# Query heads of a differential attention: ScalarE's copies ahead of the next block's exponentials, weight splits moved a step

## The edit

Nothing is computed differently. The streams of the three engines are reordered inside a head:

- TensorE: two of the three squares go ahead of `values`, the third behind them (step 3) or behind `weigh` (step 1); the first cache scores go behind `values`.
- ScalarE: in steps 3 to 7 the exponentials of the next block go behind the copies; two of three logarithms go ahead of `out`; the sample exponential of step 6 goes behind the exponentials of block 7; tanh and the table preload go to the end of their steps.
- VectorE: `low("z", i)` goes from step 1 to step 2, `low("q", i+2)` from step 3 to step 4, behind the minima of block 5.

```diff
--- before.py
+++ after.py
@@ -1700,9 +1700,9 @@
                         pe.wait_ge(s_wl[name], i + 1)
                     products(nc, psP[:, u % 2, 0:THIRD], lambda a, k: W[name][a][:, k, :], lambda b, k: thirds(Y[b][:, k, :])[j]).then_inc(s_pmm, 1)
 
-                def squares(kind, i):
+                def squares(kind, i, parts=range(3)):
                     pe.wait_ge(s_sq, R_AT[kind, i])
-                    for j in range(3):
+                    for j in parts:
                         u = P_AT[f"S{kind.upper()}{j}", i]
                         bank_free(pe, u)
                         nc.tensor.matmul(psP[:, u % 2, 0:THIRD], bones if kind == "q" else ones[:], thirds(sr[:])[j], start=True, stop=True).then_inc(s_pmm, 1)
@@ -1807,10 +1807,10 @@
                             select(i - 1)
                         if t < 3 and not last:
                             project("q", i + 1, t)
-                        if t == 3:
-                            cache_scores(i, 0)
-                            if not last:
-                                squares("q", i + 1)
+                        if t == 1 and i:
+                            squares("o", i - 1, (0, 1))
+                        if t == 3 and not last:
+                            squares("q", i + 1, (0, 1))
                         if t == 4:
                             turn_cache(i, 6)
                             turn_cache(i, 7)
@@ -1823,9 +1823,13 @@
                             values(i, t - 1)
                         elif i:
                             values(i - 1, NT - 1)
+                        if t == 3:
+                            if not last:
+                                squares("q", i + 1, (2,))
+                            cache_scores(i, 0)
                         weigh(i, t, 0)
                         if t == 1 and i:
-                            squares("o", i - 1)
+                            squares("o", i - 1, (2,))
                         if 1 <= t < 4:
                             turn_cache(i, 2 * t - 2)
                             turn_cache(i, 2 * t - 1)
@@ -1906,8 +1910,8 @@
                         act.wait_ge(s_g1, i)
                     A_(sr[:], g[:, i % 2, :], ACT.Square).then_inc(s_sq, 1)
 
-                def log(kind, i):
-                    for j in range(3):
+                def log(kind, i, parts=range(3)):
+                    for j in parts:
                         b = arrived(f"S{kind.upper()}{j}", i)
                         A_(thirds(sr[:])[j], psP[:, b, 0:THIRD], ACT.Ln, scale=1.0 if kind == "q" else 1.0 / DE,
                            bias=(eps64 if kind == "q" else K["eps"])[:, 0:1]).then_inc(s_pev, 1)
@@ -1940,21 +1944,24 @@
                     act.wait_ge(s_sel, i + 1)
                     A_(g[:, i % 2, TP:T], psO[:, 2 * P:2 * P + TS], ACT.Copy).then_inc(s_soev, 1)
 
+                def next_exps(i, t, last):
+                    if t + 1 < NT:
+                        exps(i, t + 1)
+                    elif not last:
+                        exps(i + 1, 0)
+
                 def head(i, last):
                     for t in range(NT):
-                        if t == 6:
-                            act.wait_ge(s_min, S_AT[i, "NS"] + 1)
-                            A_(SS[:], SS[:], ACT.Exp, scale=-1.0, bias=snm[:, 1:2], accum_out=ssum[:]).then_inc(s_sexp, 1)
-                        if t + 1 < NT:
-                            exps(i, t + 1)
-                        elif not last:
-                            exps(i + 1, 0)
+                        if t < 3:
+                            next_exps(i, t, last)
                         if t == 0 and i:
                             sample_out(i - 1)
                         if t < 3 and not last:
                             copy_q(i + 1, t)
+                        if t == 1 and i:
+                            log("o", i - 1, (0, 1))
                         if t == 3 and not last:
-                            log("q", i + 1)
+                            log("q", i + 1, (0, 1))
                         if t == 4:
                             copy_cache(i, 6)
                             copy_cache(i, 7)
@@ -1967,9 +1974,16 @@
                         elif i:
                             out(i - 1, NT - 1)
                             square_o(i - 1)
+                        if t == 3 and not last:
+                            log("q", i + 1, (2,))
                         copies(i, t, 0)
                         if t == 1 and i:
-                            log("o", i - 1)
+                            log("o", i - 1, (2,))
+                        if t >= 3:
+                            next_exps(i, t, last)
+                        if t == 6:
+                            act.wait_ge(s_min, S_AT[i, "NS"] + 1)
+                            A_(SS[:], SS[:], ACT.Exp, scale=-1.0, bias=snm[:, 1:2], accum_out=ssum[:]).then_inc(s_sexp, 1)
                         if 1 <= t < 4:
                             copy_cache(i, 2 * t - 2)
                             copy_cache(i, 2 * t - 1)
@@ -1983,15 +1997,15 @@
                             rstd_of("q", i + 1)
                             if i + 2 < HB:
                                 high("q", i + 2)
-                        if 4 <= t < 7:
-                            tanh_z(i, t - 4)
-                        if t == 6:
-                            act.preload_act_table_set(LN_EXP)
                         if t == 7:
                             u = arrived("SPV", i)
                             A_(OS, psP[:, u, 0:2 * DE], ACT.Copy).then_inc(s_pev, 1)
                         for r in range(1, WG[t]):
                             copies(i, t, r)
+                        if 4 <= t < 7:
+                            tanh_z(i, t - 4)
+                        if t == 6:
+                            act.preload_act_table_set(LN_EXP)
 
                 act.preload_act_table_set(LN_EXP)
                 high("q", 0)
@@ -2088,10 +2102,10 @@
                             mins(i, t + 1)
                         elif not last:
                             mins(i + 1, 0)
-                        if t == 1:
+                        if t == 2:
                             low("z", i)
-                        if t == 2 and i:
-                            gate_o(i - 1)
+                            if i:
+                                gate_o(i - 1)
                         if t == 3:
                             u = S_AT[i, "CS0"]
                             dve.wait_ge(s_smm, u + 1)
@@ -2099,7 +2113,7 @@
                                 dve.wait_ge(s_wps, W_AT[i - 1, "WS"] + 1)
                             dve.wait_ge(s_sbias, i + 1)
                             V.tensor_tensor(SS[:, 0:PAST], psS[:, u % 4, :], sbias[:, 0:PAST], ALU.add).then_inc(s_min, 1)
-                        if t == 3 and i + 2 < HB:
+                        if t == 4 and i + 2 < HB:
                             low("q", i + 2)
                         if t == 4 and not last:
                             norm_q(i + 1)
```

## The computation

```python
q, z = jnp.split(h @ w_in, [QB], axis=-1)              # h: modulated RMS norm of the residual
q = rms_norm(q.reshape(b_, t_, H_B, 2, DQK_B), g_q)    # 8 heads, two components of 64
s = einsum('bqhcd,bkhcd->bhcqk', q, k) * DQK_B ** -0.5 - slopes * dist     # causal, ALiBi
p = softmax(s); w = p[:, :, 0] - lam * p[:, :, 1]
o = einsum('bhqk,bkhe->bqhe', w, v)                    # prompt: 1024 keys; sample: 512 cached + 4 new
o = rms_norm(o, g_sub) * (1.0 - lam_init)
out = (o * jax.nn.silu(z)) @ w_out
y = x + gate * out
```

## Baseline

| | |
|---|---|
| median of 3 runs | 1857.61 us (1856.74 to 1878.01) |
| profiled execution | 1861.03 us, its span 1859.2 us |
| busy: TensorE, VectorE, ScalarE, GpSimd | 1612.4, 807.5, 692.1, 218.8 us |
| query heads, first scores to the last squares | 1136.7 to 1741.1 us of the span |
| output projection | from 1746.7 us |

### One profiled run, no edit

One profiled execution on the slowest core, in us unless ns is written; L12 is line 12 of the kernel. 1 busy time (PEld: TensorE's weight loads), 2 busy tenths in 40 slices (PEclk: granted clock), 3 DMA queues, 4 the chain that ended last, 5 costly groups with the idle time before them and its releaser, 6 DMA issues. The chain is left out here.

```text
span 1859.2 us, 31332 instructions
## 1 busy us (share of the span) xinstructions
PE 1612.4 (87%) x10531; PEld 1425.8 (77%) x10531; DVE 807.5 (43%) x1510; ACT 692.1 (37%) x1254; POOL 218.8 (12%) x359
## 2 busy tenths in 40 slices
PE   6899999999999995995999947688897887988798
PEld 3389889989989994985999946477686776765698
DVE  5617526535734744335121125344435454465421
ACT  2533125123314313114333234454545545455511
POOL 0010101000100010000000002121322223123000
PEclk8999879979978996998999978898999999999899
DMA  8621233122224024332133242323333223232343
GB/s 296 217 88 47 59 105 91 46 71 93 69 60 126 23 72 150 93 128 81 47 116 93 70 130 62 116 81 86 91 95 100 83 83 98 79 90 94 109 127 93
DMA packets 148139, 179.21 MB, mean 96 GB/s; under 512 B 14002, under 2 KB 121169, under 8 KB 148026
## 3 DMA queue, kind: packets, MB, share of 16 engines
q1 hardware_dynamic: 115610, 99.55, 16.9%
q0 software_dynamic: 21472, 65.07, 11.9%
q10 hardware_dynamic: 10944, 12.98, 2.0%
HBM read 139.84 MB, written 37.70 MB: 95 GB/s over the span
## 5 line engine op out<-in xcount | busy, mean ns | idle before, releaser
L1686 POOL DMA_DIRECT2D B<-in_cache_v x256 | 137.8, 538 | 436.3 <-issue 436.3
L1122 PE MATMUL op_ps<-op_G_high,op_w_high 128*128 128x352 f32 x384 | 127.4, 332 | 28.4 <-DVE op_G_low L1194 24.4
L1925 ACT ACTIVATE at_S<-at_S,at_nmx 128x256 f32<-128x256 f32 (+7 forms) x128 | 98.2, 768 | 119.5 <-DVE at_nmx L2054 118.7
L632 PE MATMUL gl_psP<-Hh,gl_w_high 128*128 128x352 f32 x384 | 131.0, 341 | 3.6 <-ACT gl_qT L815 2.1
L2054 DVE CUSTOM_DVE_ANT_0 at_S<-at_psS,at_bias 128x512 f32<-128x512 f32 (+3 forms) x128 | 70.4, 588 | 144.5 <-PE at_psS L1721 144.2
L632 PE MATMUL gl_psP<-Hl,gl_w_high 128*128 128x352 f32 x384 | 128.3, 334 | 0.0
L632 PE MATMUL gl_psP<-Hh,gl_w_low 128*128 128x352 f32 x384 | 127.9, 333 | 0.0
L1122 PE MATMUL op_ps<-op_G_low,op_w_high 128*128 128x352 f32 x384 | 125.5, 327 | 0.0
L1122 PE MATMUL op_ps<-op_G_high,op_w_low 128*128 128x352 f32 x384 | 125.4, 327 | 0.0
L1122 PEld LDWEIGHTS op_ps<-op_G_high,op_w_high 128*128 128x128 f32 x384 | 74.1, 193 | 30.2 <-DVE op_G_low L1194 25.4
L711 PEld LDWEIGHTS gl_psP<-cT,gl_wm 128*128 128x128 f32 x640 | 92.5, 230 | 2.9 <-issue 2.6
(11 more groups left out here) (309 smaller groups left out, 4025.1 us busy)
## 6 DMA issues: line engine op xcount, KB each, us to landing
B<-in_cache_k SPq DMA_DIRECT2D x256, 64.0 KB, 1.9
B<-in_cache_v POOLq DMA_DIRECT2D x256, 64.0 KB, 2.2
w<-in_w_in_a POOLq DMA_DIRECT2D x24, 512.0 KB, 5.4
gl_wm<-in_ada_w_b POOLq DMA_DIRECT2D x24, 512.0 KB, 4.6
gl_wm<-in_ada_w_kv POOLq DMA_DIRECT2D x16, 512.0 KB, 5.8
w<-in_w_in_b POOLq DMA_DIRECT2D x16, 512.0 KB, 5.7
su_w<-in_ada_w_a POOLq DMA_DIRECT2D x6, 1024.0 KB, 8.2
su_w<-in_ada_w_a SPq DMA_DIRECT2D x6, 1024.0 KB, 8.8
```

The lines of the kernel that those rows point to most:

```text
L632: mm = nc.tensor.matmul(out, stationary(a, k), moving(b, k), start=(k == 0 and n == 0), stop=(k == KC - 1 and n == 2))
L1122: mm = nc.tensor.matmul(ps[:, u % 2, 0:THIRD], ws[:, b, k, :], thirds(gs[:, k, :])[j], start=(k == 0 and n == 0), stop=(k == KC - 1 and n ...
L1686: pool.dma_start(vc[:, bass.ds(n, 1), :], A["cache_v"][bass.ds(page, 1), :, i:i + 1, :].rearrange("n p h d -> p (n h) d")).then_inc(s_vc, 16)
L1925: A_(s, s, ACT.Exp, scale=-1.0, bias=nmx[:, t % 2, comp, chunk:chunk + 1], accum_out=rsum[:, t % 2, comp:comp + 1]).then_inc(s_exp, 1)
```

## On the chip

Faster: a run takes 4.4% less time than it did.

| | before | after |
|---|---|---|
| median | 1857.61 us (the runs shown); 1866.0 us with one run beside after | 1781.19 us (4 runs, 1777.71 to 1784.79) |
| ratio of the runs | | 0.9563, 95% interval 0.9528 to 0.9598 |
| profiled execution | 1861.03 us | 1782.28 us |
| ahead of the first scores of the heads | 1136.7 us | 1143.9 us |
| query heads, first scores to last squares | 604.5 us | 518.5 us |

The kernel is 4.4% faster. The kernel has a faster and a slower state from launch to launch, and the ratio is that of the fast runs, so it is not quite the quotient of the two medians.

A forecast was written before the change was run, and what follows sets the result against it. TensorE was taken as the bound, with gaps before its matmuls; savings over heads 0 to 7 summed to 85.3 us, 1861.03 to 1775.7 profiled, 1773 as median. Range 1762 to 1793.

The forecast's parts named there:

- Heads 1 to 5, 64 us: The five equal query heads: 12.2 us saved each, 61.0, plus 3.0 of the first one's slow clock: 64.
- Head 6, 5.9: Query head 6, which has no wq work: 7.3 us of gaps become 1.4, 5.9 saved.
- K3, CS0, third square, combine 4: TensorE waits said to go: 1.51 before K3, 1.48 before cache scores, 0.64 before third square, 2.34 for block 4's combine.
- The walk of one head: One head through the engines: exponentials of block 3 some 3.4 us earlier, Z0 8.5 earlier, 12.2 saved a head.
- New waits: TensorE in a head: 0.3 us before first square, 0.25 at K6, 0.4 before Z0, 0.5 to 0.6 before weights (7,0).
- Z0 at full pace: First z product's 24 matmuls run at Z1's pace (3.90 us) instead of 6.43, 2.5 us saved a head.
- Head 0, 7.7: First head, pinned by cache pages until 1176.5: Z0 6.6 us earlier and 1.1 at the end, 7.7 saved.
- Head 7, 7.7: Last head, no projections: Z0 at 1697.4 instead of 1702.87, the 2.1 before the sample turn goes, 7.7 us saved.
- GpSimd's loop hides: GpSimd's value-page loop ends 23.12 us before the next begins, so a head 12 us shorter still hides it.
- A to E: Five rivals: clock still falls 0.12, Z0 keeps stall 0.10, all gaps close 0.10, gaps only move 0.04, slower 0.01.
- A: Rival: clock still falls once a head where new short waits cluster, price 15.5 us, total 1789; chance 0.12.
- C: Rival: all gaps close, 61.2 us a head, total 1763; chance 0.10.

The follow-up runs named there:

- four small moves: Changed kernel with sample exponential first, high wq behind K6/K7 copies, Square of q ahead of K2/K3 copies, last head's o gating later: 1770.13 us, ratio 0.9528.

## Afterwards

### Why the prediction was right, step by step

The forecast was 1773 us, the median is 1781.19; on the profiled scale 1775.7 against 1782.28. The query heads gave 86.0 us where the sum had 85.3. The missing 6.6 is not in the heads: the stages ahead took 7.3 us more in this launch, which the sum held constant. The range was to cover the unknown costs of the change and did not count this at all; it held because the others were small. That 86.0 comes so close to 85.3 is in part luck: head 0 gave 2.4 more than its term, head 7 1.2 less, and the two make up for each other. The term that carries the sum, heads 1 to 5, stands on its own.

- *Heads 1 to 5, 64 us*: 379.41 - 315.83 = 63.6. The five were not quite equal before, as the walk took them: in heads 1 and 2 the wait before Z0 was 2.97 and not 3.43, which cost the sum little, since head 1 lost more to the clock instead.
- *Head 6, 5.9*: 68.25 - 62.45 = 5.8.
- *K3, CS0, third square, combine 4*: all four waits are gone. Two of them were put back by the experiment that undoes the cause named (low wz back: 1.47 before K3; low wq back: 3.40 before weights (4,0)). CS0's 1.48 fell to 0.67 by VectorE's moves alone, and the rest needed the place of the cache scores behind the squares and values. The third square's 0.64 had another cause than the one I gave: it stayed with VectorE's moves alone and went with ScalarE's order alone, squares unsplit, so the exponentials ahead of the logarithms had held it, and not the missing split.
- *The walk of one head*: the exponentials of block 3 start 3.6 us earlier in the head (3.4 in the walk), Z0 8.7 (8.5). Combine 4 was put at 1.9; by the rows it was worked out from it is 1.78.
- *New waits*: squares 0.43 (I had 0.3), K6 0.42 (0.25), Z0 0.42 (0.4), sample turn 0.25 (0.1, and my own sign was none over 0.2), weights (7,0) 0.38 (0.5 to 0.6). The 0.25 before the second cache scores, counted as gone, stayed.
- *Z0 at full pace*: 3.92 us. The rule on short idle spells that the prediction names from the Trainium skill ("TensorE: Matmul & The Clock Gate", section "A second HAM failure mode: psum-queue depth-cycling") did not come true here: 2.4 us of short gaps a head and a clock of 1.00. In heads 1 to 6 the clock fell only in kernels with a gap of 1.58 us or more, and not in each of their heads.
- *The split of the squares*: credited with closing the 0.64, which it does not do, and before the experiment put at nothing. It is worth about 0.57 us a head.
- *Head 0, 7.7*: mis-sized. It went from 87.96 to 77.86, 10.1. Z0 came 6.3 us earlier in the head, as the pages and the weight load allow, but the steps behind it gave 3.8 and not 1.1, since they had been at the slow clock too: from Z0 to the end of the head the granted clock went from 0.90 to 1.00 and TensorE's busy time from 30.44 to 27.70 us.
- *Head 7, 7.7*: 6.5. Z0 came 3.8 us earlier in the head where I had 5.5. The 3 us that "come back at the cache scores" came: 3.08. Of the 2.1 before the sample turn 0.67 is left, and a wait for value pages of 0.27 is new. Such a wait was one of my signs of being wrong. It is small, but it shows that "GpSimd's loop hides" was argued from heads with 23 us to spare; in the middle heads 10.90 are left, in the last none. This was the first step that would have failed had the heads become shorter still.
- *Rivals*: none of A to E happened. The fall of the clock that A prices is real in this kernel, though, and cost 1.3 to 3.0 us a head in some heads of four experiments, those with a gap of 1.58 us or more; where only short waits cluster it was not seen. The four small moves come within 0.4 us of C's 61.2 a head.

The waits of head 7:

```profile
1619.04 1.80 PE L1764 MATMUL at_psS<-at_kcT,B 128*32 128x512 f32 x8 [3.08 <-DVE at_nmx L2068]
...
1649.07 1.05 PE L1778 MATMUL at_psW<-at_combr,at_SS 128*128 128x32 f32 x8 [0.67 <-ACT at_wT L1935]
...
1652.76 1.95 PE L1789 MATMUL at_psP<-B,at_wsT 128*32 128x128 f32 x64 [0.27 <-DMA B<-in_cache_v]
```

GpSimd in a middle head, the first value page of head 5:

```profile
1475.51 0.56 POOL L1686 DMA_DIRECT2D B<-in_cache_v  x1 [10.90 <-issue]
```

### What to carry to other kernels

On an engine that runs in order, look for the instruction that waits for something late, and see what stands behind it: here weight splits that nobody needed for three steps or more held a block's combine and the next block's minima, and two 0.5 us copies stood behind exponentials. Cost such a change by walking one period through all engines with the durations of the trace, and put a price on every new wait. For the equal periods the rest is then a multiplication (63.6 us against 64 here); the first and the last period need walks of their own, and there the misses were 2.4 and 1.2 us. Closing gaps on the bounding engine can move the bound, here first in the last head, the period with the least work: check the queues that had slack there.

### What the runs showed of the hardware

- Two periods with the same instructions and gaps can differ by 1.5 us, by the granted clock alone (67.31 us at 0.97, 65.79 at 1.00). With gaps of 1.58 and 1.70 us in one head the clock fell in every other head; with a gap of 1.70 beside ones up to 0.43, in each of heads 1 to 6. In heads 1 to 6 it did not fall with a gap of 1.47 and shorter ones (1.00 in all six), nor with gaps up to 0.68 (six profiles). The length of a gap alone does not decide: head 6 of the kernel before has gaps of 1.44, 1.49, 1.59 and 1.70 us and was granted 1.00, and a gap of 3.40 left two heads of five at 1.00. What does decide is not shown.
- The same code ahead of the heads took 1136.2 to 1144.5 us in twelve launches, so a difference of 8 us between two single profiles of this kernel is no finding; a stage's own length repeats to 1 us (518.5 and 517.5).
- GpSimd issues the cached pages, whose address it reads from a table, at one per 1.59 us; 32 of them take 51 us, which the last head of the version with the four small moves, having no projections, no longer hides (4.32 us).
